# Two transformer blocks in split fp32: the first panel by quarters of K, and the order of norm 1's factor

### What does this kernel compute?

```python
def rms_norm(x, g):
    y = xf * lax.rsqrt(jnp.mean(xf * xf, axis=-1, keepdims=True) + EPS)
    return (y * g.astype(jnp.float32)).astype(x.dtype)
...
h = rms_norm(x, norm1_g[l])
proj = h @ w_in[l]                       # 1024 x 2048: q, k, v, u
q = rms_norm(q, q_norm_g[l]); k = rms_norm(k, k_norm_g[l])    # by heads of 64
a = neighbourhood_attention(q, k, v, rpb[l])
p = multiscale_pool(u, w_pool[l], pool_scale[l])
x = x + jnp.concatenate([a, p], axis=-1) @ w_out[l]
...      # a gated FFN, then block 2: attention with sinks_2, a gated convolution, an FFN
```

### Which lines change?

x is loaded in four pieces by columns (all 512 rows each) instead of eight, and the first panel in quarters of K; VectorE, ScalarE, GpSimd and TensorE follow in quarters, with both blocks of a quarter in one pass. TensorE also does 6 and 4 products of constants. The sum for norm 1 moves to the middle of the first block of panel 1, its squares move between the copies on ScalarE, its root moves ahead of the copies of panel 2, and a root of a constant stands at the start. Panel 2 is loaded ahead of the small vectors, and these are transposed after the first block of panel 2. The root for the heads stands ahead of the copies of panel 4, the copy of panel 3 behind the squares of q and k, and the sinks' sign is changed in block 2.

```diff
+    QUARTERS = 4
+    QC = KC // QUARTERS
...
+        WARM_FIRST, WARM_NEXT = 6, 4
+        def first_cols(q, m):
+            return slice(m * HALF + q * QC * P, m * HALF + (q + 1) * QC * P)
...  # SP
-            def load_x(e):
-                c = slice(e * D // 2, (e + 1) * D // 2)
-                for t in range(NT):
-                    sp.dma_start(x_in[:, t, c], x[0, t * P:(t + 1) * P, c]).then_inc(x_landed[e][t], 16)
+            def load_x(q):
+                c = slice(q * QC * P, (q + 1) * QC * P)
+                sp.dma_start(x_in[:, :, c], x[0, :, c].rearrange("(t p) c -> p t c", p=P)).then_inc(x_landed[q], 16)
...
-            load_x(0)
-            load_first(0, first_landed)
-            load_x(1)
-            load_first(KC // 2, w_landed[0])
+            for q in range(QUARTERS):
+                load_x(q)
+                load_first(q, first_landed[q] if q < QUARTERS - 1 else w_landed[0])
             load(IN1 + 1, 1, [cols(w_in[0], IN1_ORDER[1] * 256), cols(w_in[0], IN1_ORDER[1] * 256 + P)])
...
+            load(IN1 + 2, 0, [cols(w_in[0], IN1_ORDER[2] * 256), cols(w_in[0], IN1_ORDER[2] * 256 + P)])
             for tile, r, src in vec_loads[1:]:
...
-            for n in range(2, 8):
+            for n in range(3, 8):
...  # POOL
-            for half, (signal, done) in enumerate(((first_hi, first_lo), (w_hi_ready, w_lo_ready))):
+            for q in range(QUARTERS):
+                last = q == QUARTERS - 1
                 for m in range(2):
-                    pool.wait_ge(signal, m + 1)
-                    c = slice(m * HALF + half * FIRST, m * HALF + (half + 1) * FIRST)
+                    pool.wait_ge(w_hi_ready if last else first_hi, m + 1 if last else 2 * q + m + 1)
+                    c = first_cols(q, m)
                     pool.tensor_tensor(w_lo[:, 0, c], w_stage[:, 0, c], low_of(w_hi[:, 0, c]),
-                                       ALU.subtract).then_inc(done, 1)
+                                       ALU.subtract).then_inc(w_lo_ready if last else first_lo, 1)
...  # ACT
+            act.activation(rms[:, 0:1], eps[:, 0:1], ACT.Sqrt)
...
+            def x_squares(t):
+                if t == 0:
+                    for q in range(QUARTERS):
+                        act.wait_ge(x_landed[q], 16)
+                act.activation(sq_start[:, t, :], x_in[:, t, :], ACT.Square,
+                               accum_out=x_sq[:, t:t + 1]).then_inc(x_squared, 1)
             for m in range(KC):
                 act.wait_ge(x_ready, m + 1)
                 act.activation(chunk(h_hi, m), chunk(xT, m), ACT.Copy, scale=col("norm1", m)).then_inc(x_scaled, 1)
-                if m < 2:
-                    first_high(0, m, first_landed, first_hi)
-                if m in (4, 5):
-                    first_high(1, m - 4, w_landed[0], w_hi_ready)
+                q, e = m // QC, m % QC
+                last = q == QUARTERS - 1
+                act.wait_ge((w_landed[0] if last else first_landed[q])[e], 16)
+                c = first_cols(q, e)
+                act.activation(w_hi[:, 0, c], w_stage[:, 0, c], ACT.Copy).then_inc(w_hi_ready if last else first_hi, 1)
+                if m in (3, 5):
+                    x_squares(m // 4)
             high_part(1, 1, 0)
+            x_squares(2)
+            x_squares(3)
             high_part(1, 1, 1)
...
+            norm_root(0)
             ahead(0, 0)
-            norm_root(0)
-            ahead(1, 1)
             for c in (0, 2, 1, 3):
                 qk_squares(c)
-            ahead(2, 0, [0])
+            ahead(1, 1)
             qk_roots(0)
-            ahead(2, 0, [1])
+            ahead(2, 0)
             ahead(3, 1, [0])
...  # DVE
-            for half in range(2):
-                x_take(4 * half)
-                for m in range(4 * half, 4 * half + 3):
-                    x_take(m + 1)
+            for q in range(QUARTERS):
+                for m in range(QC * q, QC * q + QC):
+                    x_take(m)
+                for m in range(QC * q, QC * q + QC):
                     x_low_of_bank(m)
-                x_low_of_bank(4 * half + 3)
...  # the copy of the vectors moves behind v_take(2, 0), neg_sink to block 2
...  # PE
+            def busy(count):
+                for _ in range(count):
+                    pe.matmul(ps[:, 4, 0:P], ones[:, :], ones[:, :], start=True, stop=True)
...
-            pe.wait_ge(const_step, 2)
+            pe.wait_ge(const_step, 3)
+            busy(WARM_FIRST)
             pe.wait_ge(norm1_landed, 16)
...
-            for m in range(KC // 2):
+            for m in range(QC):
                 turn_x(m)
+            busy(WARM_NEXT)
...
+            for q in range(QUARTERS):
+                if q + 1 < QUARTERS:
+                    for m in range(QC * (q + 1), QC * (q + 2)):
+                        turn_x(m)
+                    pe.wait_ge(first_lo, 2 * q + 2)
+                else:
+                    for m in range(2):
+                        open_block(0, m)
+                for k in range(QC * q, QC * q + QC):
                     pe.wait_ge(h_ready, k + 1)
-                    step(0, (m,), k, H, k == 0, False, banks=-1)
...
+                    step(0, (0, 1), k, H, k == 0, k == KC - 1, banks=-1)
+            open_block(1, 0)
+            for k in range(KC):
+                step(1, [0], k, H, k == 0, k == KC - 1)
+                if k == KC // 2 - 1:
+                    norm_sum(0)
+            block(1, 1)
+            block(2, 0)
             pe.wait_ge(vec_landed, 16 * (len(vec_loads) + 4))
...  # the vectors' transposes
-            norm_sum(0)
-            block(1, 1)
             pe.wait_ge(const_step, 4)
-            pe.wait_ge(vec_ready, 1)
-            block(2, 0)
             qk_sums(0)
             block(2, 1)
+            pe.wait_ge(vec_ready, 1)
             for c in range(HALF_QK):
                 spread(c)
```

More of the change, by code:

```diff
@@ L191, in two_blocks @@
         f_cv = mid[:, 10464:10464 + 4 * T].rearrange("p (b s) -> p b s", b=4)
-        x_landed = [[sem(f"x_landed{t}{e}") for t in range(NT)] for e in range(2)]
-        first_landed = [sem(f"first_landed{m}") for m in range(2)]
+        x_landed = [sem(f"x_landed{q}") for q in range(QUARTERS)]
+        first_landed = [[sem(f"first_landed{q}{m}") for m in range(2)] for q in range(QUARTERS - 1)]
         first_hi = sem("first_hi")
@@ L216, in two_blocks @@
         vec_ready = sem("vec_ready")
+        sink_ready = sem("sink_ready")
         x_turned = sem("x_turned")
@@ L309, in squares_before @@
             return NT + KC * (r - 1) if r else 0
-        FIRST = HALF // 2
         SPAN = UNITS + 3
@@ L470, in load_ffn, with load_first @@
                     load_pairs(nd, D // 256, w_d[f0 * P:(f0 + nf) * P, :], 0)
-            def load_first(k0, signals):
+            def load_first(q, signals):
                 for m in range(2):
[L475 to L478, removed]
-            load_x(0)
-            load_first(0, first_landed)
-            load_x(1)
-            load_first(KC // 2, w_landed[0])
+                    sp.dma_start(w_stage[:, 0, first_cols(q, m)].rearrange("p (k c) -> p k c", c=P),
+                                 cols(w_in[0][q * QC * P:(q + 1) * QC * P, :], m * P)
+                                 .rearrange("(k p) c -> p k c", p=P)).then_inc(signals[m], 16)
+            for q in range(QUARTERS):
+                load_x(q)
+                load_first(q, first_landed[q] if q < QUARTERS - 1 else w_landed[0])
             load(IN1 + 1, 1, [cols(w_in[0], IN1_ORDER[1] * 256), cols(w_in[0], IN1_ORDER[1] * 256 + P)])
@@ L951, in _ @@
                                   ALU.mult).then_inc(sq_added, 1)
-            dve.wait_ge(vec_turned, 1)
-            dve.tensor_copy(vec[:, KC:NV], ps[:, 5, KC:NV])
-            dve.tensor_scalar(neg_sink[:, :], sink[:, :], -1.0, None, ALU.mult).then_inc(vec_ready, 1)
             norm_factor(0)
-            dve.wait_ge(vec_ready, 1)
             def q_take(c):
@@ L1021, in _ @@
             v_take(2, 0)
+            dve.wait_ge(vec_turned, 1)
+            dve.tensor_copy(vec[:, KC:NV], ps[:, 5, KC:NV]).then_inc(vec_ready, 1)
+            dve.wait_ge(vec_ready, 1)
             qk_invert(0)
@@ L1115, in _ @@
                        .then_inc(pool_ready, 1)
+            dve.tensor_scalar(neg_sink[:, :], sink[:, :], -1.0, None, ALU.mult).then_inc(sink_ready, 1)
+            dve.wait_ge(sink_ready, 1)
             def update(n, e, par, m):
@@ L1352, in turn_x @@
                 for t in range(NT):
-                    if m % 4 == 0:
-                        pe.wait_ge(x_landed[m // 4][t], 16)
+                    if m % QC == 0 and t == 0:
+                        pe.wait_ge(x_landed[m // QC], 16)
                     ins = pe.transpose(ps[:, m % 4, t * P:(t + 1) * P], x_in[:, t, m * P:(m + 1) * P], ident[:, :])
                 ins.then_inc(x_turned, 1)
-            for m in range(KC // 2):
+            for m in range(QC):
                 turn_x(m)
+            busy(WARM_NEXT)
```

(10 more changed lines are left out.)

### What did one profiled run look like?

The page is one execution under the profiler, slowest core; times in us unless marked ns, Lnnn a source line. Parts: engine busy times, 40 slices in busy tenths (PEclk is TensorE's granted clock), DMA queues, the critical chain, the costliest instruction groups (busy, mean ns, idle before and its releaser), DMA issues.

```text
span 1222.0 us, 16808 instructions
## 1 busy us (share of the span) xinstructions
PE 1203.5 (98%) x5720; PEld 986.2 (81%) x5720; DVE 608.0 (50%) x862; ACT 483.9 (40%) x717; POOL 547.7 (45%) x312
## 2 busy tenths in 40 slices
PE   7999999999999999999999999999999999999998
PEld 5677788888888888888777888888888888888888
DVE  5447865332134313375487354466677136632652
ACT  4354544442223213244466333344455234322444
POOL 4833143544444444455332655554355444444433
PEclk9999999999999999999999999999999999999999
DMA  8521122333333233233311333343333332333221
GB/s 202 144 78 54 51 87 81 109 98 92 104 89 100 87 103 99 73 104 113 94 53 35 95 95 89 117 121 104 87 102 101 93 98 87 103 104 95 82 65 70
DMA packets 219091, 114.77 MB, mean 94 GB/s; under 512 B 4171, under 2 KB 216865, under 8 KB 219041
## 3 DMA queue, kind: packets, MB, share of 16 engines
q1 hardware_dynamic: 219025, 114.10, 32.3%
q10 hardware_dynamic: 16, 0.00, 0.0%
HBM read 111.99 MB, written 2.10 MB: 93 GB/s over the span
## 4 chain that ended last, share of the span: by engine, by line
PE 87%; DVE 4%; issue 4%; ACT 2%; DMA 1%; POOL 0%; DVEq 0%; ACTq 0%; SPq 0%
PE ps L1314 80%; PE ps L1630 3%; PE ps L1434 1%; PE ps L1424 1%; PE ps L1450 1%; ACT w_hi L629 1%; DMA w_stage<-in_w_in 1%; DVE mid L1154 1%; DVE rs L905 1%; DVE mid L883 1%; DMA mid<-in_x 0%; DVE mid L1164 0%; ACT mid L767 0%; DVE mid L1004 0%; PE ps L1621 0%
## 5 line engine op out<-in xcount | busy, mean ns | idle before, releaser
L543 POOL TENSOR_TENSOR w_lo<-w_stage,w_hi 128x1024 fp32r<-128x1024 f32 x216 | 527.0, 2446 | 645.7 <-ACT w_hi L629 645.7
L1314 PE MATMUL ps<-h_hi,w_hi 128*128 128x512 f32 x1104 | 435.9, 395 | 4.3 <-DVE mid L963 2.7
L1314 PE MATMUL ps<-h_hi,w_lo 128*128 128x512 f32 x1104 | 430.6, 390 | 0.0
L1314 PE MATMUL ps<-h_lo,w_hi 128*128 128x512 f32 x1104 | 430.4, 390 | 0.0
L629 ACT ACTIVATE w_hi<-w_stage 128x1024 fp32r<-128x1024 f32 x216 | 226.7, 1058 | 445.4 <-PE ps L1314 435.0
L1314 PEld LDWEIGHTS ps<-h_hi,w_hi 128*128 128x128 f32 x1104 | 207.6, 188 | 53.2 <-issue 8.3
L1314 PEld LDWEIGHTS ps<-h_hi,w_lo 128*128 128x128 f32 x1104 | 207.6, 188 | 43.8
L1314 PEld LDWEIGHTS ps<-h_lo,w_hi 128*128 128x128 f32 x1104 | 207.8, 188 | 43.1 <-issue 1.0
L883 DVE TENSOR_TENSOR mid<-ps,rs 128x512 f32<-128x512 f32 x130 | 88.2, 686 | 221.7 <-PE ps L1314 221.7
L1314 PE MATMUL ps<-g_hi,w_hi 128*128 128x512 f32 x496 | 193.7, 390 | 0.5 <-DVE g_lo L1166 0.5
L1314 PE MATMUL ps<-g_hi,w_lo 128*128 128x512 f32 x496 | 193.0, 389 | 0.0
(11 more groups left out here) (169 smaller groups left out, 803.5 us busy)
## 6 DMA issues: line engine op xcount, KB each, us to landing
w_stage<-in_w_up SPq DMA_DIRECT2D x66, 512.0 KB, 3.8
w_stage<-in_w_in SPq DMA_DIRECT2D x48, 512.0 KB, 3.9
w_stage<-in_w_down SPq DMA_DIRECT2D x32, 512.0 KB, 3.8
w_stage<-in_w_gate SPq DMA_DIRECT2D x22, 512.0 KB, 3.8
w_stage<-in_w_out SPq DMA_DIRECT2D x16, 512.0 KB, 3.9
w_stage<-in_w_down SPq DMA_DIRECT2D x16, 384.0 KB, 3.4
mid<-in_x SPq DMA_DIRECT2D x8, 256.0 KB, 6.0
w_stage<-in_w_attn_branch SPq DMA_DIRECT2D x8, 256.0 KB, 2.8
```

What stands on the lines that cost most here:

```text
L543: pool.tensor_tensor(w_lo[:, s, c], w_stage[:, s, c], low_of(w_hi[:, s, c]), ALU.subtract).then_inc(w_lo_ready, 1)
L1314: ins = pe.matmul(bank(par if banks is None else banks, m), a, b, start=first and i == 0, stop=last and i == 2)
```

### How fast was the old version?

| what | before |
|---|---|
| median of 3 runs | 1220.71 us |
| profiled execution | 1223.85 us, span 1222.0 us |
| PE busy | 1203.5 us, 98% |
| DVE, ACT, POOL busy | 608.0, 483.9, 547.7 us |
| granted clock, mean | 0.998 |
| PE pauses to 90 us | DMA norm gain 3.2, DMA x 3.0, DVE take 2.7, POOL w_lo 1.6 us |

### What was expected?

It took TensorE as the late engine, so only its pauses count: 1.7 + 0.66 + 2.69 + 1.66 = 6.7 us gained, less 0.7 us for small new waits, giving 1214.7 us, range 1212.6 to 1217.6.

### Faster or slower?

About level: a run takes 0.4% less time than it did.

The kernel after takes 1215.94 us (median of 6 runs, 1215.59 to 1215.96), against 1220.50 us before (6 runs, 1219.84 to 1221.80): ratio 0.996, 95% interval 0.995 to 0.997, so 4.56 us less. The profiled execution after took 1215.90 us (span 1214.1), as its timed runs do; that of before took 1223.85 us, 3.35 us over its timed median. The two traces thus differ by 7.95 us, and only 4.56 us of that is the change.

The account below looks back on a forecast made before the run.

Parts of the forecast that it names:

- The early factor: Norm 1's factor before panel 2: root ahead of copies, sum within panel 1; factor near 33 us, panel 2 near 36.
- The pause of 2.69 us before panel 2: TensorE waits for the first q block to leave PSUM, which needs norm 1's factor; all 2.69 us go.
- the slow products behind it: 24 products behind the pause before panel 2 take 7.32 us, later 5.66; the 1.66 us lost in clock go.
- The constants: Warming products on TensorE, forecast to run in idle time; no term in the sum.
- The earlier start: Head of TensorE: with x and first panel in quarters, first product near 10.1 us instead of 11.81, 1.7 us gained.
- The first quarter of x: Load at the head: first quarter estimated at 5.5 to 6 us instead of a half at 7.85.
- The pause of 0.66 us before the last part of panel 0: TensorE's wait at 20.24 us for the second half's low parts; goes, as TensorE needs 3.7 us a quarter, DVE and ScalarE about 3.
- small new waits: Allowance for new waits behind the head: 0.7 us taken off the summed gain.

### Why the prediction came out as it did

The forecast was 1214.7 us (1212.6 to 1217.6), faster; measured were 1215.94. The direction and the range held, the sum did not hold term by term.

**The main cause** is that the factor of norm 1 comes early enough for the gains at the head to last. TensorE can start panel 2 only when the first q block is out of PSUM, and that take needs the factor. In all five profiles with norm 1 and panel 2 in the old order the take ended at 37.8 to 40.8 us and panel 2 began 0.14 us behind it, however early TensorE itself was ready (35.8 us with quarters and constants). The change brings the reciprocal's end to 31.2 us, and panel 2 waits for nothing. With quarters and constants but norm 1 and panel 2 in the old order the kernel took 1220.62 us (ratio 1.0, 0.9991 to 1.001); with the constants alone 1219.75 (0.9996, 0.9984 to 1.0009); with everything but the quarters 1217.36 and with everything but the constants 1217.27 (both 0.9971); with all of it 1215.94 (0.996). On the early factor each of the two parts of the head is worth 1.3 to 1.4 us, about 2.7 together if they add up; without it both together are worth at most 1.1 us by the interval. The early factor with neither part of the head was not run: by subtraction of the medians (4.56 less 1.42 and 1.33) I estimate 1.8 us for it. The run with the old order also put back the small vectors, the heads' root and the table load, so that it is the factor among these is read from TensorE's wait of 2.19 us for the take, and no run moves the factor alone.

**The point where the gains show** is the start of the second block of panel 2. It was at 49.27 and 46.08 us in two profiles of the kernel before (1223.85 and 1220.65 us), at 47.08 with only the root moved ahead of the copies (1220.98), at 45.51 with the constants alone (1219.99), at 46.28 with quarters and constants in the old order (1220.13), at 43.28 and 43.35 without quarters and without constants (1217.35 and 1217.27), and at 42.02 after (1215.90). The time behind it, profiled time less that start, is 1173.85 to 1174.58 us in all of them.

**The pause of 2.69 us before panel 2 and the slow products behind it, 1.66 us more, both to be won back: the step that failed.** I took both from one profile, 4.35 us, and added them to the gain at the head. That execution was 3.35 us over the timed median, a difference that already stood in the page and the times and that I should have asked about. The same kernel profiled again (1220.65 us) had a delay of 0.14 us before panel 2 and no slow products behind it. Panel 2's landing had held the root back in the first profile; in the second it landed 3.2 us earlier, the root waited for the sum on TensorE, and the take ended 1.6 us earlier. These 1.6 us and the 1.66 us of slow products are what the first profile took longer (3.2 us). The other 1.1 us of its pause were TensorE's own lead: in the second profile the first twelve products took 4.84 us instead of 3.1, and TensorE came to panel 2 later. A lead at the head and the pause behind it stand for the same time, so both cannot be won back. That the sum still came within 1.3 us of the measured time is in part luck: the faster first products, which had no term, made up for much of what was not there.

**The constants.** I said of the 6 and 4 products of constants that they run in idle time and gave them no term. They run nearly in idle time: the first transposes of x start at 4.96 us behind them and at 4.72 without them, and the first product comes 0.11 us later. But they are worth 1.33 us: without them the second block of panel 2 starts 1.33 us later, with the first twelve products taking 4.33 us instead of 2.90. Ahead of those products TensorE had done transposes and little else, and seven came at the pace of 1.2 GHz. The Trainium skill, page "TensorE: Matmul & The Clock Gate", section "What's actually happening", says that the slow clock is the default and that activity releases it. The trace without the constants agrees, with products 0.43 us apart at first and 0.23 later. The Trainium skill, same page, section "Part 4: PE-mode transpose", says that transposes do not count as busy in the way that products do. The traces agree in part: without the constants the products behind the 8 transposes at 7.98 us were slow, but in the first profile of the kernel before, which has no constants either, the products behind the 13 transposes at 7.85 us were 0.23 us apart almost at once. No run put products of constants in the place of the transposes.

**The earlier start: the first product near 10.1 us, 1.7 us gained.** It came at 9.71 us, 2.10 us before the first profile of the kernel before and 1.49 before the second. In five profiles with x in halves the first product starts at 10.61 to 11.82 us, as the half of x lands earlier or later, so the gain is 0.9 to 2.1 us. The mechanism was right, and 1.7 lies in that range. The first quarter of x was there sooner than the 5.5 to 6 us that I took: its transposes start at 4.72 us in the trace without the constants.

**The pause of 0.66 us before the last part of panel 0, for GpSimd's low parts, which I had go away.** It shrank to 0.44 us: the products of the quarter before end near 20.0 us, and GpSimd's last subtraction runs from 19.62 to 20.36.

**The early factor and the sum.** I had it stand near 33 us with panel 2 starting near 36; it stood at 31.2 and panel 2 began at about 35.1. That step held. The time gained, counted from the second profile of before, up to the second block of panel 2, is 1.49 us from the start, 1.94 from the pace of the first twelve products, 0.22 from the shorter pause, and 0.41 between the end of panel 0 and that block, together 46.08 - 42.02 = 4.06 us. The two profiled times differ by 4.75; of the 0.7 us behind that point, 0.5 is a wait of TensorE for a low part in block 2's FFN, which both profiles of before show and the profile after does not. It is absent too in the profile with only the root moved ahead of the copies, where that part of the code is as before, so I can't say that the change removed it. I had taken off 0.7 us for small new waits; none shows in TensorE's waits after, so nothing of that term was measured.

### What carries over to other kernels?

When a profiled execution is slower than the timed median by a good part of the gain that is forecast from it (3.35 us against 4.35 here), profile again before adding up its pauses: a pause that hangs on a race between two engines may not be in the typical run. And look for the gate behind the stretch that is made faster; an earlier start gave nothing clear of the noise here until what holds the next stage (one factor, behind a landing, a root and a 3.35 us reciprocal) was moved ahead as well. A few products of constants in idle time ahead of the first real ones were worth 1.33 us in TensorE's pace once that gate was gone.

### What did the runs show of the hardware that I had not expected?

- The slow first products do not show in the granted clock. In the second profile of the kernel before, products 0.43 us apart stand in windows whose granted clock reads 1.00, while the slow products behind the pause of 2.19 us stand in one that reads 0.58. The row of the former (span of the window: width and busy time of TensorE, then the other engines' busy times, granted clock, DMA share, GB/s):

```profile
12.00:14.00 2.00, 2.00 (x6) 1.52 (x6) 1.31 (x2) 0.67 (x1) 0.39 (x1) 1.00 1.20 291
```

  Read the distance between starts, not the clock column alone. The Trainium skill, page "TensorE: Matmul & The Clock Gate", section "Seeing it yourself", warns that the recorded clock events are not always reliable. This row bears it out at the start of the kernel.
- The same program does not find the same pace in every execution. In the first profile of the kernel before the first twelve products took 3.1 us (11.81 to 14.91), in the second 4.84. The Trainium skill, same page, section "What's actually happening", says that the number of slow products differs from run to run of one kernel. These two profiles agree, with none and with nine.
- A short pause of TensorE did not cost it its pace, a longer one did. Behind pauses of 0.51 and 1.24 us before panel 2 the 24 products took 5.72 and 5.69 us; behind pauses of 2.19 and 2.69 us they took 7.33 and 7.32.
- ScalarE's first copy of panel 2 began at 31.66 us in one profile of the kernel before and at 28.29 in the other; what moves the landing was not tried. All kernels with norm 1 and panel 2 in the old order spread more: 1218.71 to 1225.24 us over 25 runs of the kernel before, and 1218.27 to 1223.18 over 10 with quarters and constants in the old order, against 1216.81 to 1217.91 and 1216.46 to 1217.81 over 10 each with the early factor and one of the two parts of the head. With the new order the spread went along with the wait; that the landing makes the spread is likely, not shown.
